# Second mixer of a two-layer decoder on 8 cores: values beside ones as stationary operand, memory heads first, the causal mask as a matmul, smaller rings for the sample's steps

## The chip, the cores and the metric

The kernel runs on the 8 cores of one Trainium2 chip. Each core takes one of 8 prompts (2048 rows) and 16 of 128 sample sequences (8 new rows each, 2048 past rows in a paged cache); the cores exchange nothing. The metric is the device time in microseconds (us) of the slowest core. The granted clock of TensorE is given as a share: 1.00 is 2.4 GHz, 0.50 is 1.2 GHz.

## The reference

Two layers. Layer 0 mixes by causal pooling, layer 1 by attention with forgetting; both add a 4-head cross-attention into 256 memory rows, then an output projection and a SwiGLU block. Layer 1's mixer, which is what changes:

```python
z = rmsnorm(h, g_mix[1]) @ w_in[1]
z_tok, z_mem = z[..., :512], z[..., 512:]
q = rmsnorm(z_tok.reshape(B, S, 8, 64), g_fox_q[0])
s = einsum('bqhd,bkhd->bhqk', q, k) * 64 ** -0.5
s = s + (f_q[..., :, None] - f_k[..., None, :])      # cumulative log-forget values
p = softmax(where(k_pos <= q_pos, s, -inf))
tok = einsum('bhqk,bkhd->bqhd', p, v)                # 8 heads of 64
qm = rmsnorm(z_mem.reshape(B, S, 4, 128), g_mem_q[1])
mo = mem_attention(qm, mem_k[1], mem_v[1])           # 4 heads of 128, 256 memory rows
h = h + concatenate([tok, mo], -1) @ w_out[1]
```

The prompt attends to its own 2048 rows, each sample sequence to 2048 cached rows (gathered by page) and its 8 new ones.

## The kernel before

The program is five instruction streams written out by hand, one per engine (`pe`, `act`, `dve`, `pool`, `sp`), joined by semaphores. Activations lie transposed, features on partitions and rows as columns: four prompt tiles of 512 rows (0 to 3) and the sample's tile of 128 (4). The order is: loads, memory keys and values, mixer 0, SwiGLU 0 (`ffn(0)`), the shared keys and values (`project`, `keys`), mixer 1, SwiGLU 1 (`ffn(1)`).

Mixer 1 runs over the tiles J = 0 to 3. A tile has: the norm; `in_proj` (64 matmuls with 512 columns, and one for the square sums of each head pair, L429); the attention; the memory heads (`mem_scores` L457, values and sums L470 and L475); `out_proj` (64 matmuls, L631).

The attention of a tile goes over 8 heads, and in each over the key blocks kc = 0 to 4J+3 of 128 keys, 320 blocks in all. The last four of a head are diagonal: there only 512, 384, 256 and 128 of the query columns count. A block is one score matmul (L840: 64 rows, up to 512 columns), an exponential on ScalarE that writes the tile `PT` (L1188), for a diagonal block a multiplication of its 128 x 128 corner with a triangle on GpSimd (L1801), and the value matmuls. Those take `PT` as the stationary operand, 128 columns of it at a time, and stream 64 values and a one (L860: 65 columns, up to four per block), so that the result has rows on partitions and its last column is the sum of the weights. VectorE divides by it (L1609, L1613) into `otok`, TensorE transposes `otok` back at the end of the tile (L880, 16 transposes), and ScalarE and VectorE copy that to `X1`. TensorE issues the scores two blocks ahead of the values.

The sample is worked off in 144 steps (`STEPS`: for each of 16 sequences, eight of kind "f", 256 cached rows each, and one of kind "m", the memory). They are cut into `slot()` calls, 146 on each engine, spread over the stages: 32 in the shared keys and values, and in each tile one after the norm, three in `in_proj`, one after each memory head and one after every fourth block (80 in the attentions). Slot s of TensorE issues the values of step s-2 (L552, L555), the transposes of the keys of step s (L584) and the scores of step s-1 (L598). VectorE copies the transposes to `KTg` (L1313) and adds the bias into `tmpS` (L1337), ScalarE takes the exponential into `Ps` (L1016), GpSimd gathers keys and values from HBM into `Kr` and `Vr` by indirect DMAs (L1688, L1698). `KTg`, `tmpS`, `Ps`, `biasb` and `lfg` have two buffers each, `Kr` and `Vr` three.

A wait of an engine holds up everything behind it on that engine. Banks of PSUM are given in turn: 0 to 4 (`ALL`) for scores, transposes and memory heads, 6 and 7 (`LONG`) for the sums of a head.

Of the kernel before, what the change touches and what calls it, by code (L numbers as in the profile page):

```python
# [18 lines left out]
BPC = DB // NB  # L19
# [125 lines left out]
def build_program(nphys=NPHYS, known=None):  # L145
# [64 lines left out]
    masks_b = sb("masks_b", [128, 128], BF16)  # L210
# [73 lines left out]
    Vp = [sb("Vp%d" % i, [128, 4, 8, 65], BF16, a) for i in range(4)]  # L284
    lfgs = [sb("lfg%d" % i, [128, 16, 8], F32, a) for i in range(2)]
    Ps = [sb("Ps%d" % i, [128, 192], BF16, a) for i in range(2)]
# [10 lines left out]
    otok = sb("otok", [128, 4, 8, 64], BF16, [place["xk"] + 4096])  # L297
# [86 lines left out]
    RS = Slots(2)  # L384

# [25 lines left out]
    def pe(e):  # L411
# [113 lines left out]
        def slot():  # L525
# [3 lines left out]
            if kind == "f" and j == 0:  # L529
                kb = ("fb", b)  # L530
                bk = B.take(ALL, kb)
                w.wait_ge(*B.empty(kb))
                w.wait_ge(*T.at("cum", b))
                e.matmul(bk[:, 0:8], lhsT=cst[:, C_GE:C_GE + 128], rhs=lfgs[b % 2][:, 15, :], start=True, stop=True).then_inc(*B.full(kb))
            n = s - 2
            kind, b, j = step(n)
            P, V = Ps[n % 2], Vr[n % 3]
            if kind:
                w.wait_ge(*p_ready(n))
                w.wait_ge(T.sem("vr%d" % (n % 3)), 16 * (n // 3 + 1))  # L540
# [34 lines left out]
            n = s  # L575
            if step(n)[0]:
                kt = ("tr", n)
                B.take(ALL, kt)
                w.wait_ge(*B.empty(kt))
                w.wait_ge(T.sem("kr%d" % (n % 3)), 16 * (n // 3 + 1))  # L580
                for c in range(4):
                    for r in range(2):
                        o = (c * 2 + r) * 128
                        tr = e.transpose(B.tb(kt)[:, o:o + 128], Kr[n % 3][:, r, c * 128:(c + 1) * 128], ident_b)  # L584
                tr.then_inc(*B.full(kt))
# [7 lines left out]
            if kind == "f":  # L593
                w.wait_ge(*T.at("qbd", 7))
                for r in range(3 if j == 7 else 2):
                    for c in range(4):
                        o = (r * 4 + c) * 16
                        mm = e.matmul(bk[:, o:o + 16], lhsT=KTs[:, c, :] if r == 2 else KTg[n % 2][:, c, r, :],  # L598
                                      rhs=qbd[:, c, b, :], start=True, stop=True)
                mm.then_inc(*B.full(ks))  # L600
            elif kind == "m":
                w.wait_ge(*B.drained(("ip", 1, 4, 7)))
                for mc in range(2):
                    for h in range(4):
                        o = (mc * 4 + h) * 8
                        mm = e.matmul(bk[:, o:o + 8], lhsT=KTg[n % 2][:, h, mc, :], rhs=qms1[:, h, b * 8:(b + 1) * 8],
                                      start=True, stop=True)
                mm.then_inc(*B.full(ks))

        def out_proj(l, i):  # L610
            n = TILES[i][1]
            cat = CAT[(l, i)]
            for c in range(8):
# [3 lines left out]
                for kk in range(8):  # L617
                    if kk < 4:
# [209 lines left out]
        for J in range(4):  # L828
# [4 lines left out]
            def scores(J, h, kc):  # L833
# [6 lines left out]
                e.matmul(bk[:, nq0:512], lhsT=KTp[kc // 4][hp, c, (kc % 4) * 128:(kc % 4 + 1) * 128],  # L840
                         rhs=qT[hp, c, nq0:512], start=True, stop=True).then_inc(*B.full(key))

            blocks = BLOCKS[J]
            scores(*blocks[0])
            scores(*blocks[1])
            for k, (_, h, kc) in enumerate(blocks):
# [6 lines left out]
                acc = B.t(ka)[:, 0:260].rearrange("p (q e) -> p q e", q=4)  # L853
                nq0 = max(0, kc - 4 * J)
                if kc >= 4 * J:
                    w.wait_ge(*T.at("mask", (J, h, kc)))
                else:
                    w.wait_ge(*B.drained(("at", J, h, kc)))
# [10 lines left out]
            mem_scores(1, J, 0)  # L869
            for tp in range(2):  # L870
                key = ("ot", J, tp)
                B.take(ALL, key)
                w.wait_ge(*B.empty(key))
                for t2 in range(2):
                    tq = tp * 2 + t2
                    for c in range(4):
                        o = (t2 * 4 + c) * 128
                        w.wait_ge(*B.drained(("ac", J, 2 * c)))
                        w.wait_ge(*B.drained(("ac", J, 2 * c + 1)))
                        tr = e.transpose(B.tb(key)[:, o:o + 128],  # L880
                                         otok[:, tq, 2 * c:2 * c + 2, :].rearrange("p a d -> p (a d)"), ident_b)
                tr.then_inc(*B.full(key))
            mem_prompt(1, J)
# [24 lines left out]
    def act(e):  # L908
# [96 lines left out]
        def slot():  # L1005
# [4 lines left out]
            P = Ps[n % 2]  # L1010
            if kind and n >= 2:
# [991 lines left out]
```

## Time and profile before

| what | value |
|---|---|
| median of 3 runs | 2669.36 us (2669.11 to 2681.46) |
| profiled execution, its own time | 2673.76 us |
| its span, slowest core | 2671.5 us |
| spans of the 8 cores | 2648.4 to 2671.5 us |
| PE, ACT, DVE, POOL busy | 80%, 29%, 37%, 17% of the span |

PE is TensorE, ACT ScalarE, DVE VectorE, POOL GpSimd. All times within the program are counted from the start of the span of core 0, the slowest. Mixer 1 lies between 1367 and 2137 us.

### The profile page before, as it was taken

How to read it: one execution, taken by the hardware profiler on the slowest of the kernel's cores; microseconds unless marked ns; L12 is line 12 of the kernel's file. 1: busy time of each engine (PE TensorE's matmuls, PEld its weight loads, DVE VectorE, ACT ScalarE, POOL GpSimd, SP SyncE). 2: the span in 40 equal slices, each digit the busy share in tenths (PEclk: the TensorE clock that was granted, in tenths of full speed). 3: DMA queues.
4: the chain of work that ended last, by engine and by line, in shares of the span. 5: the costliest groups of instructions: out<-in, count | busy, mean ns of one | idle time of the engine just before them, and what ended most of it. 6: DMA issues, size and time to landing. Idle time of an engine off the chain costs nothing.

```text
span 2671.5 us, 43446 instructions; the slowest of 8 cores (2648.4 to 2671.5 us)
## 1 busy us (share of the span) xinstructions
PE 2149.8 (80%) x15144; PEld 1122.7 (42%) x15144; DVE 980.5 (37%) x1945; ACT 763.6 (29%) x1567; POOL 457.2 (17%) x582
## 2 busy tenths in 40 slices
PE   4433666699999998666676787898799899999998
PEld 3122222244444443333334354455355544444445
DVE  1311333354324445444433323223322344433445
ACT  1212433340111011322234343444454441111012
POOL 0012000200000001121224252344244200000000
PEclk9655778799999999666675857656755799999999
DMA  8166000232133105354465364466666342123103
GB/s 216 56 104 87 1 0 1 32 55 37 21 48 48 25 1 89 59 92 90 90 112 81 57 90 72 67 95 97 85 101 97 57 64 32 23 41 48 24 1 135
DMA packets 130346, 168.90 MB, mean 63 GB/s; under 512 B 12140, under 2 KB 73708, under 8 KB 130139
## 3 DMA queue, kind: packets, MB, share of 16 engines
q0 software_dynamic: 115328, 134.39, 35.0%
q1 hardware_dynamic: 14811, 31.74, 3.3%
q8 instruction: 131, 2.15, 0.3%
q14 instruction: 76, 0.62, 0.1%
HBM read 278.90 MB, written 20.51 MB: 112 GB/s over the span
## 4 chain that ended last, share of the span: by engine, by line
PE 66%; issue 10%; ACT 9%; DVE 7%; DMA 5%; POOL 2%; ACTq 0%; DVEq 0%; SPq 0%; POOLq 0%; another core or an unknown queue 0%
PE bank L652 24%; PE bank L668 12%; PE bank L631 4%; PE bank L443 4%; PE bank L778 4%; PE bank L840 3%; PE bank L584 3%; PE bank L860 3%; DMA mks<-cmk 2%; DMA stg<-xp 2%; PE bank L421 2%; ACT PT L1188 2%; PE bank L552 2%; ACT rstd L930 1%; ACT xn L941 1%
## 5 line engine op out<-in xcount | busy, mean ns | idle before, releaser
L652 PE MATMUL bank<-xn,wgu 128*128 128x512 bf16 (+1 forms) x3520 | 654.1, 348 | 2.7 <-DVE xn L1229 2.5
L652 PEld LDWEIGHTS bank<-xn,wgu 128*128 128x128 bf16 x3520 | 316.4, 98 | 337.2 <-issue 6.6
L1282 DVE TENSOR_TENSOR hT<-bank,hT 128x512 f32<-128x512 f32 (+1 forms) x560 | 327.5, 607 | 118.4 <-PE bank L631 60.1
L1039 ACT ACTIVATE sg<-bank 128x512 f32<-128x512 f32 (+1 forms) x220 | 117.0, 533 | 800.5 <-PE bank L652 797.4
L668 PE MATMUL bank<-aT,wdn 128*128 128x512 bf16 (+1 forms) x1760 | 329.4, 348 | 1.2 <-DVE hT L1282 0.8
L1371 DVE TENSOR_TENSOR aT<-bank,sg 128x512 bf16<-128x512 f32 (+1 forms) x220 | 134.0, 611 | 483.9 <-PE bank L652 482.7
L668 PEld LDWEIGHTS bank<-aT,wdn 128*128 128x128 bf16 x1760 | 157.4, 98 | 169.6 <-issue 6.9
L1698 POOL DMA_INDIRECT Vr<-cv,idx x128 | 123.0, 961 | 491.5 <-PE bank L555 238.8
L1188 ACT ACTIVATE PT<-bank,biasJ 128x512 bf16<-128x512 f32 (+1 forms) x320 | 186.8, 617 | 61.2 <-PE bank L840 29.2
L1313 DVE COPY KTg<-bank 128x1024 bf16<-128x1024 bf16 x144 | 99.1, 688 | 264.1 <-PE bank L584 259.4
L840 PE MATMUL bank<-qT,KTp 64*128 64x512 bf16 (+1 forms) x320 | 171.5, 541 | 0.1
L1658 POOL DMA_DIRECT2D wgu<-w_gu x44 | 38.9, 890 | 702.8 <-PE bank L668 455.8
L860 PE MATMUL bank<-Vp,PT 128*128 128x65 bf16 x1088 | 117.0, 241 | 46.1 <-POOL PT L1801 36.1
L552 PE MATMUL bank<-Ps,Vr 128*64 128x8 bf16 x2048 | 76.2, 191 | 81.2 <-ACT Ps L1016 48.5
L1688 POOL DMA_INDIRECT Kr<-ck,idx x128 | 123.3, 963 | 86.2 <-PE bank L584 44.3
L860 PEld LDWEIGHTS bank<-Vp,PT 128*128 128x128 bf16 x1088 | 67.6, 120 | 166.4 <-issue 162.6
L584 PE MATMUL bank<-cb,Kr 128*128 128x128 bf16 x1152 | 132.9, 287 | 0.0
L1016 ACT ACTIVATE Ps<-tmpS 128x128 bf16<-128x128 f32 (+1 forms) x128 | 40.4, 316 | 287.5 <-DVE tmpS L1337 157.9
L552 PEld LDWEIGHTS bank<-Ps,Vr 128*64 128x64 bf16 x2048 | 66.0, 142 | 100.7 <-issue 94.9
L778 PE MATMUL bank<-wkv,xk 128*128 128x512 bf16 x256 | 96.7, 535 | 9.6 <-DVE xk L1229 4.6
L584 PEld LDWEIGHTS bank<-cb,Kr 128*128 128x128 bf16 x1152 | 98.9, 129 | 4.6
L443 PE MATMUL bank<-xn,w0in 128*128 128x512 bf16 (+1 forms) x320 | 78.8, 392 | 16.6 <-DVE xn L1229 15.5
(235 smaller groups left out, 2219.6 us busy)
## 6 DMA issues: line engine op xcount, KB each, us to landing
wgu<-w_gu POOLq DMA_DIRECT2D x44, 512.0 KB, 8.6
wdn<-w_down POOLq DMA_DIRECT2D x10, 1024.0 KB, 14.7
stg<-xp SPq DMA_DIRECT2D x16, 512.0 KB
y_p<-stg SPq DMA_DIRECT2D x16, 512.0 KB
wmkv<-w_mkv POOLq DMA_DIRECT2D x4, 1024.0 KB, 33.5
mks<-cmk POOLq DMA_DIRECT2D x16, 256.0 KB, 4.2
mvs<-cmv POOLq DMA_DIRECT2D x16, 256.0 KB, 4.3
vrp<-stg SPq DMA_DIRECT2D x16, 256.0 KB
```

The source lines that it names most:

```text
L443: mm = e.matmul(bk[:, 0:n], lhsT=wt[:, kk, c * 128:(c + 1) * 128], rhs=X[:, kk, 0:n], start=kk == 0, stop=kk == 7)
L552: e.matmul(bk[hh * 64:(hh + 1) * 64, c * 8:(c + 1) * 8], lhsT=src, rhs=P[:, o:o + 8], start=j == 0 and r == 0 and h < 2, stop=r == 2, skip ...
L584: tr = e.transpose(B.tb(kt)[:, o:o + 128], Kr[n % 3][:, r, c * 128:(c + 1) * 128], ident_b)
L652: mm = e.matmul(bk[:, 0:n], lhsT=wgu[s][:, kk, half, jj * 128:(jj + 1) * 128], rhs=xn[i][:, kk, :], start=kk == 0, stop=kk == 7)
L668: mm = e.matmul(bk[:, 0:n], lhsT=wd[:, jj, c * 128:(c + 1) * 128], rhs=aT[i][:, jj, :], start=jj == 0, stop=jj == nj - 1)
L778: mm = e.matmul(bk[:, 0:m], lhsT=x[:, kk, cs], rhs=wt[:, kk, :], start=kk == 0, stop=kk == 7)
L840: e.matmul(bk[:, nq0:512], lhsT=KTp[kc // 4][hp, c, (kc % 4) * 128:(kc % 4 + 1) * 128], rhs=qT[hp, c, nq0:512], start=True, stop=True).the ...
L860: mm = e.matmul(acc[:, tq, :], lhsT=PT[PTS[(J, h, kc)]][:, tq * 128:(tq + 1) * 128], rhs=Vp[kc // 4][:, kc % 4, h, :], start=kc == 0 and t ...
L1188: e.activation(out=PT[PTS[(J, h, kc)]][:, nq0:512], in_=B.t(key)[:, nq0:512], func=AF.Exp, scale=0.125, bias=biasJ[:, kc, h:h + 1]).then_i ...
L1282: e.tensor_tensor(out=hT[i][:, c, :], in0=B.t(key)[:, 0:n], in1=hT[i][:, c, :], op=ALU.add).then_inc(*B.drain(key))
L1371: e.tensor_tensor(out=aT[i][:, 2 * jb + jj, :], in0=B.t(key)[:, 0:n], in1=sg[SGS[(l, j, i)]][:, 0:n], op=ALU.mult).then_inc(*B.drain(key))
L1688: e.indirect_dma_start(out=Kr[n % 3][:, :, :].rearrange("p r f -> p (r f)"), out_offset=None, in_=ck, in_offset=bass.IndirectOffsetOnAxis( ...
```

## The change

1. The value matmul is turned round. `Vp` holds for each pair of heads 64 values, 64 ones, 64 values; a window of 128 columns of it (`value_weights`) is the stationary operand, and the exponentials stream past it with up to 512 columns, one matmul per block. The result has features on partitions; half of its partitions hold the sum, 64 times. There is no `otok` and no transpose back. ScalarE takes the reciprocal of the sum (`den`: logarithm, then exponential), VectorE multiplies into `X1` (`divide`).
2. The mask: a diagonal block gets one more matmul (identity times `later_b`, 128 columns, 0 or -1e9) into the scores' bank. GpSimd's multiplication is gone.
3. `mem_scores` and `mem_prompt` of a tile come ahead of its attention.
4. The sample's steps: `Vr` has two buffers, `KTg`, `tmpS`, `Ps`, `biasb` and `lfg` one; the values of step s are loaded in GpSimd's slot s, no longer in slot s-1; TensorE's slot has the transposes last; VectorE's slot has the bias ahead of the copy to `KTg`.

```diff
-    Vp = [sb("Vp%d" % i, [128, 4, 8, 65], BF16, a) for i in range(4)]
+    Vp = [sb("Vp%d" % i, [128, 4, 4, 3, 64], BF16, a) for i in range(3)]
...
-    Vr = [sb("Vr0", [128, 2, 512], BF16, [place["mvb0"]])] + [sb("Vr%d" % i, [128, 2, 512], BF16, a) for i in (1, 2)]
-    KTg = [sb("KTg%d" % i, [128, 4, 2, 128], BF16, a) for i in range(2)]
+    Vr = [sb("Vr0", [128, 2, 512], BF16, [place["mvb0"]]), sb("Vr1", [128, 2, 512], BF16, a)]
+    KTg = sb("KTg", [128, 4, 2, 128], BF16, a)
...
+    def value_weights(kc, h):
+        pair = Vp[kc // 4][:, kc % 4, h // 2, :, :].rearrange("p a d -> p (a d)")
+        return pair[:, (h % 2) * 64:(h % 2) * 64 + 128]
...
+                if diagonal:
+                    w.wait_ge(*T.at("later", 0))
+                    mm = e.matmul(bk[:, nq0:nq0 + 128], lhsT=ident_b, rhs=later_b[:, :], start=False, stop=True, skip_group_check=True)
+                mm.then_inc(*B.full(key))
+            mem_scores(1, J, 0)
+            mem_prompt(1, J)
             blocks = BLOCKS[J]
...
-                for tq in range(nq0, 4):
-                    mm = e.matmul(acc[:, tq, :], lhsT=PT[PTS[(J, h, kc)]][:, tq * 128:(tq + 1) * 128],
-                                  rhs=Vp[kc // 4][:, kc % 4, h, :], start=kc == 0 and tq == nq0, stop=kc == 4 * J + tq,
-                                  skip_group_check=True)
+                mm = e.matmul(B.t(ka)[:, nq0:512], lhsT=value_weights(kc, h), rhs=PT[PTS[(J, h, kc)]][:, nq0:512],
+                              start=kc == 0, stop=kc == 4 * J + 3, skip_group_check=True)
...
+            def den(h):
+                e.activation(out=rstds[s][lo:lo + 64, :], in_=B.t(ka)[64 - lo:128 - lo, :], func=AF.Ln, scale=1.0).then_inc(*T.inc("oln", (J, h)))
+                e.activation(out=rstds[s][lo:lo + 64, :], in_=rstds[s][lo:lo + 64, :], func=AF.Exp, scale=-1.0).then_inc(*T.inc("rstd", u))
...
         def load_values(n):
-            if kind and n >= 3:
-                w.wait_ge(*values_done(n - 3))
+            if kind and n >= 2:
+                w.wait_ge(*values_done(n - 2))
...
-            load_values(s + 1)
+            load_values(s)
             load_keys(s + 3)
...
-            e.memset(Vp[i][:, :, :, 64:65], 1.0)
+            e.memset(Vp[i][:, :, :, 1, :], 1.0)
```

TensorE of the kernel before, tile 0, from the last projection on: scores and values of the first head, then the first lines of a slot.

```order
L443 MATMUL bank<-X_143,w1in 128x512 x8
L429 MATMUL bank<-sq_64,cb 128x512
L429 MATMUL bank<-sq_65,cb 128x512
L840 MATMUL bank<-qT,KTp_124 128x512
L840 MATMUL bank<-qT,KTp_124 128x384
L840 MATMUL bank<-qT,KTp_124 128x256
L860 MATMUL bank<-Vp_128,PT_148 128x65 x4
L840 MATMUL bank<-qT,KTp_124 128x128
L860 MATMUL bank<-Vp_128,PT_149 128x65 x3
L840 MATMUL bank<-qT,KTp_124 128x512
L860 MATMUL bank<-Vp_128,PT_150 128x65 x2
L840 MATMUL bank<-qT,KTp_124 128x384
```

TensorE of the kernel after at the same place (L465 and L478 are the memory heads, L849 the scores, L853 the mask, L870 the values); the three other memory heads with their slots are left out.

```order
L451 MATMUL bank<-X_139,w1in 128x512 x8
L437 MATMUL bank<-sq_65,cb 128x512
L437 MATMUL bank<-sq_66,cb 128x512
L465 MATMUL bank<-qm_140,mkT_60 128x512 x4
L478 MATMUL bank<-Pm_141,mvb_62 128x512 x2
...
L849 MATMUL bank<-qT,KTp_125 128x256
L853 MATMUL bank<-later_b,cb 128x128
L870 MATMUL bank<-PT_143,Vp_129 128x512
L849 MATMUL bank<-qT,KTp_125 128x128
L853 MATMUL bank<-later_b,cb 128x128
L870 MATMUL bank<-PT_144,Vp_129 128x384
```

The memory heads have moved ahead of the scores, a block's up to four value matmuls of 65 columns have become one with as many columns as the block has queries, and each diagonal block has its mask matmul.

ScalarE in tile 0, two heads further on, before:

```order
L1188 ACTIVATE PT_150<-bank,biasJ 128x256
L1188 ACTIVATE PT_151<-bank,biasJ 128x128
L1188 ACTIVATE PT_148<-bank,biasJ 128x512
L1188 ACTIVATE PT_149<-bank,biasJ 128x384
L1016 ACTIVATE Ps_134<-tmpS_166 128x128
```

and after (L1182 is the block's exponential, L1010 that of the slot):

```order
L1182 ACTIVATE PT_145<-bank,biasJ 128x256
L1182 ACTIVATE PT_146<-bank,biasJ 128x128
L1193 ACTIVATE rstd_63<-bank 64x512
L1195 ACTIVATE rstd_63<-rstd_63 64x512
L1182 ACTIVATE PT_143<-bank,biasJ 128x512
L1182 ACTIVATE PT_144<-bank,biasJ 128x384
L1010 ACTIVATE Ps<-tmpS 128x128
```

Two operations per head stand now between the exponentials of its last block and those of the next head's first.

## Rows read from the trace of the kernel before

**Rows 1.** The page: busy time by engine; clock and DMA in 40 slices.

```profile
PE 2149.8 (80%) x15144; PEld 1122.7 (42%) x15144; DVE 980.5 (37%) x1945; ACT 763.6 (29%) x1567; POOL 457.2 (17%) x582
...
PEclk9655778799999999666675857656755799999999
```

**Rows 2.** Windows, the attentions of tiles 0 to 3: length, busy, clock, DMA share, GB/s.

```profile
1407.00:1455.00 48.00, 35.37 (x404) 23.06 (x405) 13.62 (x39) 18.27 (x41) 28.08 (x48) 0.50 0.53 78
1531.00:1622.00 91.00, 77.62 (x848) 47.46 (x849) 23.93 (x71) 40.79 (x81) 43.68 (x64) 0.50 0.58 87
1704.00:1839.00 135.00, 119.45 (x1280) 71.93 (x1282) 32.90 (x94) 63.65 (x122) 58.46 (x80) 0.50 0.62 92
1913.00:2091.00 178.00, 164.98 (x1768) 99.39 (x1768) 42.63 (x121) 86.13 (x161) 76.24 (x99) 0.50 0.74 106
```

**Rows 3.** Waits of TensorE between 1375 and 2140 us: total, times, longest.

```profile
PE bank L860 <- POOL PT L1801: 36.1, 37, 3.0
```

**Rows 4.** Timeline of TensorE, tile 2: one slot, then full blocks.

```profile
1771.39 0.38 PE L552 MATMUL bank<-Ps,Vr 128*64 128x8 bf16 x8
...
1772.05 1.03 PE L584 MATMUL bank<-cb,Kr 128*128 128x128 bf16 x8
1772.87 0.41 PE L598 MATMUL bank<-qbd,KTg 128*128 128x16 bf16 x8
1773.21 0.60 PE L840 MATMUL bank<-qT,KTp 64*128 64x512 bf16 x1
1773.75 0.40 PE L860 MATMUL bank<-Vp,PT 128*128 128x65 bf16 x4
...
1776.70 0.38 PE L552 MATMUL bank<-Ps,Vr 128*64 128x8 bf16 x8
```

**Rows 5.** Windows of the same form: `in_proj` with slots, memory heads.

```profile
1383.00:1400.00 17.00, 13.41 (x124) 6.35 (x124) 5.34 (x9) 9.18 (x17) 3.73 (x4) 0.98 0.55 80
1843.00:1860.00 17.00, 11.47 (x167) 7.05 (x165) 6.17 (x15) 9.45 (x18) 6.63 (x7) 0.96 0.64 96
```

**Rows 6.** Timeline of TensorE, tile 0's projection at 0.50.

```profile
1375.60 7.31 PE L443 MATMUL bank<-X,w1in 128*128 128x512 bf16 x14
1382.71 0.63 PE L429 MATMUL bank<-sq,cb 128*128 128x512 bf16 x1
```

**Rows 7.** Groups of ScalarE and VectorE: busy, mean ns, idle before.

```profile
L1188 ACT ACTIVATE PT<-bank,biasJ 128x512 bf16<-128x512 f32 x224 | 146.5, 682 | 47.0 <-PE bank L840 21.9 <-PE bank L860 16.6 <-DVE biasJ L1599 4.8
...
L1188 ACT ACTIVATE PT<-bank,biasJ 128x512 bf16<-128x512 f32 (+1 forms) x320 | 186.8, 617 | 61.2 <-PE bank L840 29.2
...
L1016 ACT ACTIVATE Ps<-tmpS 128x128 bf16<-128x128 f32 x81 | 25.0, 309 | 184.8 <-issue 103.0 <-DVE tmpS L1337 81.8
...
L975 ACT ACTIVATE rstd<-rstd 128x512 f32<-128x512 f32 x12 | 7.6, 630 | 1.1
L973 ACT ACTIVATE rstd<-bank 128x512 f32<-128x512 f32 x12 | 7.2, 596 | 1.5 <-PE bank L475 1.4
...
L1259 DVE TENSOR_TENSOR X<-bank,rstd 128x512 bf16<-128x512 f32 x12 | 8.3, 691 | 27.6 <-ACT rstd L975 22.8 <-issue 4.8
```

**Rows 8.** A window with much DMA, at the start of tile 3's attention.

```profile
1920.00:1925.00 5.00, 5.00 (x62) 3.05 (x62) 1.15 (x3) 2.59 (x5) 2.02 (x2) 0.50 1.34 168
```

**Rows 9.** The page: GpSimd's gathers of values; DMA issues with KB and us to landing.

```profile
L1698 POOL DMA_INDIRECT Vr<-cv,idx x128 | 123.0, 961 | 491.5 <-PE bank L555 238.8
...
wgu<-w_gu POOLq DMA_DIRECT2D x44, 512.0 KB, 8.6
...
mvs<-cmv POOLq DMA_DIRECT2D x16, 256.0 KB, 4.3
```

**Rows 10.** Timeline of TensorE, tile 0: transposes of `otok`.

```profile
1455.75 1.91 PE L880 MATMUL bank<-cb,otok 128*128 128x128 bf16 x16
1457.46 1.06 PE L457 MATMUL bank<-qm,mkT 128*128 128x512 bf16 x2
```

**Rows 11.** Groups of VectorE: filling 1024 columns with a constant.

```profile
L1569 DVE MEMSET qbd<- 128x1024 bf16 x1 | 0.9, 912 | 0.2 <-issue 0.2
```

More of the change, by code:

```diff
@@ L574, in slot @@
                 mm.then_inc(*B.full(ko))
[L575 to L585, printed above, removed]
             n = s - 1
@@ L605, in slot @@
                         o = (mc * 4 + h) * 8
-                        mm = e.matmul(bk[:, o:o + 8], lhsT=KTg[n % 2][:, h, mc, :], rhs=qms1[:, h, b * 8:(b + 1) * 8],
+                        mm = e.matmul(bk[:, o:o + 8], lhsT=KTg[:, h, mc, :], rhs=qms1[:, h, b * 8:(b + 1) * 8],
                                       start=True, stop=True)
                 mm.then_inc(*B.full(ks))
+            n = s
+            if step(n)[0]:
+                kt = ("tr", n)
+                B.take(ALL, kt)
+                w.wait_ge(*B.empty(kt))
+                w.wait_ge(T.sem("kr%d" % (n % 3)), 16 * (n // 3 + 1))
+                for c in range(4):
+                    for r in range(2):
+                        o = (c * 2 + r) * 128
+                        tr = e.transpose(B.tb(kt)[:, o:o + 128], Kr[n % 3][:, r, c * 128:(c + 1) * 128], ident_b)
+                tr.then_inc(*B.full(kt))
         def out_proj(l, i):
@@ L839, in scores @@
                 nq0 = max(0, kc - 4 * J) * 128
-                e.matmul(bk[:, nq0:512], lhsT=KTp[kc // 4][hp, c, (kc % 4) * 128:(kc % 4 + 1) * 128],
-                         rhs=qT[hp, c, nq0:512], start=True, stop=True).then_inc(*B.full(key))
+                diagonal = kc >= 4 * J
+                mm = e.matmul(bk[:, nq0:512], lhsT=KTp[kc // 4][hp, c, (kc % 4) * 128:(kc % 4 + 1) * 128],
+                              rhs=qT[hp, c, nq0:512], start=True, stop=not diagonal, skip_group_check=True)
+                if diagonal:
[4 more added lines that the diff above has]
+            mem_prompt(1, J)
             blocks = BLOCKS[J]
@@ L868, in pe @@
                     slot()
[L869 to L883, printed above, removed]
             if J == 3:
@@ L1009, in slot @@
             kind, b, j = step(n)
-            P = Ps[n % 2]
-            if kind and n >= 2:
-                w.wait_ge(*values_done(n - 2))
+            P = Ps
+            if kind and n >= 1:
+                w.wait_ge(*values_done(n - 1))
             if kind == "f":
@@ L1195, in act @@
                     block(*blocks[k + 2])
+                if k > 2 and blocks[k - 2][2] == 4 * J + 3:
+                    den(blocks[k - 2][1])
                 if k % 4 == 3:
                     slot()
-            exps(1, J, 0)
-            w.wait_ge(*B.filled(("ot", J, 0)))
-            w.wait_ge(*B.filled(("ip", 1, J, 7)))
-            e.copy(out=X1[:, 0:4, 0:256].rearrange("p c (q t) -> p q c t", q=2),
-                   in_=B.tb(("ot", J, 0))[:, :].rearrange("p (q c t) -> p q c t", q=2, c=4)).then_inc(*B.drain(("ot", J, 0)))
-            mem_prompt(1, J)
+            den(7)
         slot()
@@ L1556, in keys @@
                 w.wait_ge(*B.drained(("kc", i, t)))
-                for k in range(2):
-                    e.tensor_copy(out=biasbs[k][:, 16, :], in_=nfnew[:, :])
+                e.tensor_copy(out=biasb[:, 16, :], in_=nfnew[:, :])
             if q % 2:
@@ L1793, in pool @@
                 gu_weights(1, 1)
[L1794 to L1807 removed]
+            for h in range(4):
+                slot()
+            for k in range(len(BLOCKS[J])):
                 if k % 4 == 3:
                     slot()
[L1810 to L1811 removed]
         w.wait_ge(*B.filled(("op", 1, 3, 7)))
```

178 lines of the change are left out of this document (86 added, 92 removed).

## The prediction

> **What bounds the kernel now.** I read the page first, then windows cut along the stages, then the waits of TensorE, then its timeline. The page shows TensorE busy for 80% of the span, no other engine over 37%, and a slice row in which the granted clock is 9 tenths in the SwiGLU stages and 5 to 8 in mixer 1 [rows 1]. So TensorE sets the end, at two speeds. The windows say where the slow speed lies: the four attentions take 48 + 91 + 135 + 178 = 452 us, and through all of them the clock is 0.50, though TensorE is busy for 397 of those 452 [rows 2]. What is idle, 55 us, is to two thirds the wait of a value matmul for GpSimd's mask (36.1 us between 1375 and 2140 us) [rows 3]. The timeline shows the steady period: a slot of 1773.21 - 1771.39 = 1.82 us, then four blocks in 1776.70 - 1773.21 = 3.49 us, 0.87 us each, of which 0.54 is the score matmul and 0.33 the four value matmuls [rows 4]. In between is nothing to take out: in this stage only the matmuls' own time and the clock can move the end.
>
> **The change at the old clock (0.50).** A matmul of 512 columns takes 0.43 to 0.44 us there: the 16 of two output blocks take 1382.71 - 1375.60 = 7.11 us (the row counts 14, two records are missing) [rows 6], and eight transposes of 128 columns take 0.82 us, 0.10 to 0.11 each [rows 4].
> - A full block becomes 0.43 + 0.43 = 0.86 us against 0.87: nothing. Streaming 512 columns costs more than four times 65 (0.33), and gives it back because the score matmul no longer shows its own weight load (0.54 becomes 0.43).
> - The four diagonal blocks of a head: 1280 columns of scores (1.07), 1280 of values (1.07), four masks of 128 (0.43), in all 2.56 us.
> - So the attentions need 80 x 1.82 (slots) + 192 x 0.86 (full blocks) + 32 x 2.56 (heads' diagonals) = 146 + 165 + 82 = 393 us. I leave 10 us of waits: 403, that is **-49 us**. Nearly all of it is the waits of [rows 3], whose mask goes.
>
> **The change and the clock.** Both sides of the clock are in the rows. The memory heads, slots between them, ran at 0.96 with TensorE busy for 11.5 of 17 us, the projection with its slots at 0.98 with 13.4 of 17 [rows 5]; the attention of tile 3 stays at 0.50 with 165 of 178 [rows 2]. The slots are the same in all three, so it is not they that hold the clock down, and it is not idle time. What differs is what stands between them: there matmuls of 128 rows and 512 columns, here a score matmul on 64 rows and values of 65 columns. After the change every second matmul of the attention is of the first kind, and a tile's memory heads, of that kind only, run directly ahead of it. That makes me expect the attentions at 1.00 for most of their time. I take three quarters, because a TensorE that waits for data now and then may fall back, and half of the columns still stream on 64 rows.
>
> The Trainium skill, "TensorE: Matmul & The Clock Gate", section "Why this matters for your kernels", says that a TensorE kept continuously busy gets its full clock and that idle gaps lose it. Tile 3's attention, 93% busy at 0.50, disagrees. By that rule this change, which makes TensorE hardly busier, would leave the clock where it is and the time at the second case below.
>
> At 1.00 TensorE is no longer the limit of a period (four blocks and a slot): half of 3.44 us for the blocks and half or a little more of the slot's 1.82 us, some 2.8 us. Three others are near:
> - ScalarE: four exponentials of 0.68 and the slot's 0.31 are 3.0, with its wait for the slot's scores about 3.4. Over all 320 blocks the exponentials are 186.8 us, 2.3 per period; with the slot's 0.31 and the two new operations per head, priced by L973 and L975 (32 x 1.23 = 39 us, 0.5 per period), 3.1 us of work per period on the mean [rows 7].
> - DMA: tile 3 moves 106 GB/s over 178/32 = 5.56 us, 0.59 MB per step [rows 2]. At the 168 GB/s of the most loaded stretch that is 3.5 us [rows 8]; by busy share, 0.74 x 5.56, it is 4.1.
> - The two value buffers: below.
>
> I take 3.9 us, between 3.5 and 4.1 but nearer to the share, since eight cores will want it together. Then 80 x 3.9 = 312 us, **-140 us** if the clock is full throughout; with three quarters, 0.25 x 403 + 0.75 x 312 = 335 us, **-117 us**.
>
> **The rest.**
> - The transposes of `otok` go: 1457.46 - 1455.75 = 1.71 us per tile [rows 10], **-7**, at 0.50.
> - `den` and `divide` lie off TensorE's path inside a tile: the head's bank is wanted again two heads later, after at least three blocks and a slot (4.4 us), and the chain is 0.60 + 0.63 on ScalarE and 0.69 on VectorE (L1259's form) [rows 7]. At a tile's end `out_proj` waits for the last head's: with its starts some 2.2 us, behind it only the rest of a slot and three matmuls. **+1.5** each, **+6**. Uncovered it would be +9.
> - The memory heads come after the last head norms, where TensorE waits, so they begin at 0.50 instead of behind dense transposes: **+6** for four. The first value matmul of a tile waited for the first exponentials; now the first memory values do: 0.
> - `out_proj` starts behind an attention; where that ran at 0.50 it begins so (its first dozen matmuls, 0.43 instead of 0.22 each, my guess): 2.5 us a tile, a quarter of 10, **+2.5**.
> - Filling the ones: four fills of 0.91 us on VectorE [rows 11], 3.6 us at the start of the shared keys, partly beside the first projection: **+2**.
> - Tile 3: GpSimd issues four loads of `wgu` (8.6 us to landing each [rows 9]) ahead of slots that now follow at memory-head pace, and a value load is one slot nearer to its use: **+5**, once.
> - Single buffers (`KTg`, `tmpS`, `Ps`, `biasb`): 0. In slot s VectorE's bias needs the exponential that ScalarE took in slot s-1, the copy to `KTg` needs scores that TensorE issues ahead of the transposes it waits for anyway, and ScalarE's exponential waits for values that TensorE issues ahead of the scores it waits for anyway. No wait reaches past its own slot. Behind ScalarE's wait stand the next blocks' exponentials, two of which are done ahead. If I am wrong, it costs the length of the chain, some 2 us per slot, and shows first in the attentions.
>
> Sum: -117 - 7 + 6 + 6 + 2.5 + 2 + 5 = -102 us on the profiled execution's 2673.8: 2571. The median of the runs is 4.4 us lower: **2567 us**; I say 2565.
>
> **The rivals.**
> 1. *Attentions mostly at the full clock*, as above, 2565; its own range is 2510 (3.5 us per period and no falling back: -172 instead of -117) to 2610 (a quarter of the time only). Chance 0.58.
> 2. *The clock stays at 0.50.* For it: half the columns stream on 64 rows as before, and no row shows such a mix. Against it: [rows 5]. Then -49 - 7 + 6 + 6 + 10 + 2 + 5 = -27: 2642. Chance 0.24.
> 3. *The full clock, but the value ring binds.* Two buffers make a loop: values done, issue (0.96 us [rows 9]), landing, values two slots later. A period is half of landing + 1.6 us. With the 4.3 us of a 256 KB load it is 3.0 us, hidden; with the 8.6 us of `wgu` [rows 9] 5.1 us. At 5.1 the attentions take 408 us: 2640. Chance 0.07.
> 4. *The ring makes it slower.* The same loop, with landings of 12 us when eight cores gather at once: 6.8 us per period, 544 us for the attentions, +92, and with the rest about 2770. It decides from a landing of some 9.5 us on, where the period comes to the present 452/80 = 5.65. The loaded stretch of [rows 8], at 168 GB/s, speaks against it. Chance 0.06.
> 5. *The stall only changes its name.* The masks' waits go, but `den`, 1.23 us in front of the next exponentials for 32 heads (39 us), makes TensorE wait at 0.50: the attentions then take 442 us, 2670. Against it: ScalarE is idle for about half of the attentions [rows 2]. Chance 0.05.
>
> **How the numbers follow.** A difference of 0.5%, 13 us, is about what a measurement of this kernel can tell from none. Faster than that: case 1 (0.58), most of 2 (0.20) and 3 (0.07), 0.85. Same: 0.04 of case 2 and case 5, 0.09. Slower: case 4, 0.06. The range has to take in case 2 to reach 0.8: 2510 to 2650.
>
> **What would show it.** Windows over the four attentions: clock near 0.9 on the mean and about 335 us in all would show case 1; clock 0.50 and 400 us case 2. The waits of L870 for GpSimd are gone in any case. If TensorE's slot waits (L560) with VectorE and ScalarE long done, it is the value load: case 3 or 4. ScalarE's share of the attentions should rise from 46% to over 70% in case 1. What would make the prediction wrong is above all the clock: it is worth 90 us, and no row shows this mix of matmuls.

## The result and the profile after

| | before | after |
|---|---|---|
| median of 4 runs each | 2670.55 us (2669.11 to 2681.46) | 2692.03 us (2690.87 to 2692.79) |
| profiled execution, slowest core | [rows 1] | 2692.23 us, span 2690.7 us |
| ratio to before | | 1.0071, 95% interval 1.0044 to 1.0098 |

The change makes the kernel 0.7% slower, some 20 us; I had forecast 2565 us. Runs in which one die was clocked lower than the other are left out of all ratios (not of the medians given as measured), and experiment 8 kept too few others for one. Rows of after are of core 5, its slowest. The page of after, busy time by engine and granted clock in 40 slices, against [rows 1]:

```profile
PE 2221.1 (83%) x14440; PEld 1077.0 (40%) x14440; DVE 991.2 (37%) x1905; ACT 813.6 (30%) x1627; POOL 402.0 (15%) x454
...
PEclk9655777799999999676676857656755699999999
```

TensorE does 704 matmuls less and is busy for 71 us more, and the clock's digits in mixer 1 are within one of what they were. Windows over the four attentions of after, cut as those of [rows 2]:

```profile
1413.00:1458.00 45.00, 41.54 (x390) 20.27 (x389) 14.73 (x34) 26.84 (x55) 16.09 (x18) 0.53 0.67 98
1537.00:1628.00 91.00, 89.43 (x723) 39.08 (x725) 23.86 (x54) 51.24 (x94) 31.73 (x34) 0.51 0.64 95
1710.00:1852.00 142.00, 140.54 (x1111) 60.06 (x1109) 35.59 (x90) 76.03 (x135) 47.50 (x51) 0.51 0.63 92
1933.00:2125.00 192.00, 190.53 (x1467) 80.10 (x1465) 43.64 (x106) 100.51 (x175) 59.78 (x66) 0.50 0.60 89
```

They take 470 us against 452, at a clock of 0.50 to 0.53, and TensorE is busy for 462 of them: the idle time of before is gone, and more than its size has come back as busy time. Where, the timeline shows. First the weight loader (PEld) and the matmuls of two full blocks in tile 3 of after; the columns are start, length, engine, line, and in brackets the idle time before it:

```profile
2014.07 0.10 PEld L870 LDWEIGHTS bank<-PT,Vp 128*128 128x128 bf16 x1 [0.44 <-issue]
2014.07 0.61 PE L870 MATMUL bank<-PT,Vp 128*128 128x512 bf16 x1
...
2014.61 0.10 PEld L849 LDWEIGHTS bank<-qT,KTp 64*128 64x128 bf16 x1 [0.44 <-issue]
2014.61 0.61 PE L849 MATMUL bank<-qT,KTp 64*128 64x512 bf16 x1
2015.15 0.10 PEld L870 LDWEIGHTS bank<-PT,Vp 128*128 128x128 bf16 x1 [0.44 <-issue]
2015.15 0.61 PE L870 MATMUL bank<-PT,Vp 128*128 128x512 bf16 x1
...
2017.85 0.29 PEld L560 LDWEIGHTS bank<-Ps,Vr 128*64 128x64 bf16 x8 [0.44 <-issue]
```

Every matmul starts 0.54 us after the one before it, score and value alike, where 512 columns at this clock take 0.43. The loader is idle for 0.44 us, as long as the previous matmul streams, and only then loads (0.10): no weight load is hidden. A full block takes 1.08 us, not 0.86. Then the diagonal blocks, TensorE alone:

```profile
2021.95 0.61 PE L849 MATMUL bank<-qT,KTp 64*128 64x512 bf16 x1
2022.49 0.29 PE L853 MATMUL bank<-later_b,cb 128*128 128x128 bf16 x1
2022.57 0.63 PE L870 MATMUL bank<-PT,Vp 128*128 128x512 bf16 x1
2023.13 0.50 PE L849 MATMUL bank<-qT,KTp 64*128 64x384 bf16 x1
```

A mask matmul adds 0.08 us (2022.57 - 2022.49), since it shares the turn from 64 to 128 rows with the value matmul behind it. Four of TensorE's waits between 1375 and 2160 us (total, times, longest):

```profile
PE bank L560 <- DVE Ps L1304: 18.9, 6, 7.3
...
PE bank L870 <- ACT PT L1182: 4.6, 4, 2.0
PE bank L639 <- DVE X L1618: 4.4, 3, 2.1
...
PE bank L560 <- DMA Vr<-cv,idx: 3.9, 2, 3.6
```

The 36.1 us of [rows 3] are gone. In the four attentions the wait for exponentials (L870) is nearly all that is left of these; of the slot's 18.9 us (L560) 0.9 us lie there, the rest in `in_proj` and the memory heads. `divide` costs `out_proj` 4.4 us (L639), and value loads held TensorE up twice, for 3.9 us in all. Outside of the attentions something was gained: the stage of shared keys and values, first to last projection, before (core 6) and after:

```profile
1055.00:1350.00 295.00, 190.10 (x1647) 105.06 (x1645) 126.06 (x311) 82.59 (x239) 58.07 (x61) 0.68 0.45 84
```

```profile
1059.00:1344.00 285.00, 186.89 (x1679) 104.42 (x1680) 128.18 (x302) 81.59 (x240) 61.10 (x64) 0.69 0.46 86
```

### The profile page after: what moved, and what is told of

It is laid out like the page before. It is cut to its first block, busy times and chain, and to the rows that moved or that the text cites. A ratio compares the mean times of both kernels' runs of the same rounds, so it can differ in the third digit from the quotient of the medians.

```text
span 2690.7 us, 41764 instructions; the slowest of 8 cores (2661.9 to 2690.7 us)
## 1 busy us (share of the span) xinstructions
PE 2221.1 (83%) x14440; PEld 1077.0 (40%) x14440; DVE 991.2 (37%) x1905; ACT 813.6 (30%) x1627; POOL 402.0 (15%) x454
## 4 chain that ended last, share of the span: by engine, by line
PE 72%; ACT 8%; issue 6%; DVE 6%; DMA 6%; POOL 1%; DVEq 0%; ACTq 0%; another core or an unknown queue 0%; SPq 0%; POOLq 0%
PE bank L660 24%; PE bank L676 12%; PE bank L849 5%; PE bank L870 5%; PE bank L639 5%; PE bank L451 3%; PE bank L786 3%; PE bank L615 3%; DMA mks<-cmk 2%; PE bank L560 2%; DMA stg<-xp 2%; PE bank L429 2%; ACT rstd L924 2%; PE bank L595 1%; PE bank L853 1%
## 5 line engine op out<-in xcount | busy, mean ns | idle before, releaser
L1182 ACT ACTIVATE PT<-bank,biasJ 128x512 bf16<-128x512 f32 (+1 forms) x320 | 195.6, 622 | 126.2 <-PE bank L849 69.5
L870 PE MATMUL bank<-PT,Vp 128*128 128x512 bf16 (+1 forms) x320 | 176.6, 554 | 5.1 <-ACT PT L1182 4.6
L849 PE MATMUL bank<-qT,KTp 64*128 64x512 bf16 (+1 forms) x320 | 170.7, 536 | 2.5 <-DVE X L1264 2.5
L560 PE MATMUL bank<-Ps,Vr 128*64 128x8 bf16 x2048 | 77.1, 192 | 76.0 <-DVE Ps L1304 30.9
L1325 DVE SCALAR_TENSOR_TENSOR tmpS<-bank,biasb 128x128 f32<-128x128 f32 (+1 forms) x128 | 38.0, 297 | 215.8 <-PE bank L595 212.3
L560 PEld LDWEIGHTS bank<-Ps,Vr 128*64 128x64 bf16 x2048 | 66.7, 144 | 116.5 <-issue 113.9
L1010 ACT ACTIVATE Ps<-tmpS 128x128 bf16<-128x128 f32 (+1 forms) x128 | 40.4, 316 | 166.5 <-DVE tmpS L1325 163.7
```

The lines of the kernel that those rows point to most:

```text
L560: e.matmul(bk[hh * 64:(hh + 1) * 64, c * 8:(c + 1) * 8], lhsT=src, rhs=P[:, o:o + 8], start=j == 0 and r == 0 and h < 2, stop=r == 2, skip ...
L849: mm = e.matmul(bk[:, nq0:512], lhsT=KTp[kc // 4][hp, c, (kc % 4) * 128:(kc % 4 + 1) * 128], rhs=qT[hp, c, nq0:512], start=True, stop=not ...
L870: mm = e.matmul(B.t(ka)[:, nq0:512], lhsT=value_weights(kc, h), rhs=PT[PTS[(J, h, kc)]][:, nq0:512], start=kc == 0, stop=kc == 4 * J + 3, ...
L1182: e.activation(out=PT[PTS[(J, h, kc)]][:, nq0:512], in_=B.t(key)[:, nq0:512], func=AF.Exp, scale=0.125, bias=biasJ[:, kc, h:h + 1]).then_i ...
```

## The experiments

Theory R: between a score matmul (weights on 64 rows) and a value matmul (128 rows) the weight load is exposed, and the 64 rows also hold the clock at 0.50. Rival W: a wait of the program that stands ahead of a matmul holds its weight load back, and the records show that as idle time of the loader. In this section rows of before are of core 6; rows of an experiment are of its slowest core, in 1 and 2 of core 5, whose span is 1 and 6 us shorter. The windows quoted run from the first to the last score matmul of tile 3, which in after is 188 us:

```profile
1934.00:2122.00 188.00, 186.66 (x1417) 77.68 (x1416) 42.97 (x105) 99.29 (x173) 59.46 (x64) 0.50 0.60 89
```

and in before 171 us:

```profile
1905.00:2076.00 171.00, 161.22 (x1723) 96.85 (x1722) 41.43 (x117) 85.84 (x158) 73.44 (x95) 0.50 0.74 107
```

**1. After, scores on 128 rows.**

```diff
-mm = e.matmul(bk[:, nq0:512], lhsT=KTp[kc // 4][hp, c, ...], rhs=qT[hp, c, nq0:512], ...
+mm = e.matmul(bk[:, nq0:512], lhsT=KTp[kc // 4][:, c, ...], rhs=qT[:, c, nq0:512], ...
```

> The score matmuls use all 128 rows (the scores of a pair of heads come out added, so the tokens' outputs of mixer 1 differ); the columns, the waits and the order are those of the kernel after, where a full block takes 1.08 us at clock 0.50 instead of my 0.86, because 0.11 us of weight load shows between score and value matmul and again between value and score. Theory R (rows): a weight load is not done beside a matmul that uses another number of rows (64 against 128); then nothing shows here, a full block takes 0.86 us, the attentions lose some 45 us and the time is about 2645 at clock 0.50. Theory W (waits): a wait that stands ahead of a matmul holds its weight load back; then the block stays at 1.08 us and the time at 2692. On the clock: if it is the 64 rows of the scores that keep it at 0.50, it rises here in the attentions and the time comes to 2530 to 2570; if not, it stays at 0.50.

Measured: 2549.31 us, ratio 0.9549 (0.9528 to 0.9570). Window of tile 3, and TensorE in it:

```profile
1849.00:1979.00 130.00, 105.97 (x1426) 60.19 (x1423) 41.44 (x105) 89.82 (x175) 60.10 (x65) 0.95 0.88 130
```

```profile
1951.19 0.38 PE L849 MATMUL bank<-qT,KTp 128*128 128x512 bf16 x1
1951.41 0.38 PE L870 MATMUL bank<-PT,Vp 128*128 128x512 bf16 x1
1951.63 0.38 PE L849 MATMUL bank<-qT,KTp 128*128 128x512 bf16 x1
1951.84 0.38 PE L870 MATMUL bank<-PT,Vp 128*128 128x512 bf16 x1
```

The matmuls are 0.21 to 0.22 us apart, the clock is 0.95, and 188 us have become 130. The same instructions, columns and waits, other rows: R holds as a whole. Its two halves are not told apart yet. What this kernel leaves out: a head pair's scores come out added.

**2. Before, with the same edit (L840).**

> The kernel before with the same edit of the scores (128 rows, outputs of mixer 1 differ). Theory R: its block of 0.87 us loses 0.1 to 0.2 us, 2630 to 2650. Theory W: no change, 2670. The clock should stay at 0.50 under either, since the values still have 65 columns.

Measured: 2624.51 us, ratio 0.9839 (0.9817 to 0.9862).

```profile
1879.00:2029.00 150.00, 111.83 (x1726) 77.28 (x1725) 41.48 (x117) 81.73 (x158) 72.63 (x95) 0.76 0.84 121
```

I had been wrong here: the clock rises in the old form too, to 0.58, 0.62, 0.76 and 0.76 in tiles 0 to 3. So the 64 rows of the scores held it down before the change as well. It rises less far than in experiment 1; whether for the values' four matmuls of 65 columns or because TensorE is busy for only 75% of the window is not shown.

**3. After, the value's waits ahead of the next score.** The score two blocks ahead is issued behind `w.wait_ge(*B.drained(("at", J, h, kc)))`, not in front of it.

> The kernel after, in which TensorE waits for a block's exponential ahead of the score matmul that is issued before it, so that no wait stands between the score matmul and the value matmul. Theory W: the value's weight load is hidden, 0.11 us for each of 320 blocks, about 2658. Theory R: the loads stay visible, 2692, or up to 10 us more because the scores are issued later.

Measured: 2693.36 us, ratio 1.0100 (1.0082 to 1.0118). The loader, ahead of a value matmul with no wait in front of it:

```profile
2011.59 0.10 PEld L870 LDWEIGHTS bank<-PT,Vp 128*128 128x128 bf16 x1 [0.44 <-issue]
```

Its 0.44 us of idleness is still there, and nothing moves: W falls.

**4. After, in pairs: two scores, then two values.**

```diff
-                if k + 2 < len(blocks):
+                if k % 2 == 0 and k + 2 < len(blocks):
                     scores(*blocks[k + 2])
+                    scores(*blocks[k + 3])
```

> The kernel after, with the attention's matmuls in pairs: two scores, two values, so that the number of rows changes half as often; every matmul keeps its wait. Theory R: half of the visible weight loads go, 0.11 us for each of 320 blocks, about 2658. Theory W: 2692.

Measured: 2663.22 us, ratio 0.9984 (0.9973 to 0.9995).

```profile
2007.90 1.03 PE L849 MATMUL bank<-qT,KTp 64*128 64x512 bf16 x2
2008.87 1.04 PE L871 MATMUL bank<-PT,Vp 128*128 128x512 bf16 x2
2009.84 1.03 PE L849 MATMUL bank<-qT,KTp 64*128 64x512 bf16 x2
2010.80 1.04 PE L871 MATMUL bank<-PT,Vp 128*128 128x512 bf16 x2
2011.77 0.38 PE L560 MATMUL bank<-Ps,Vr 128*64 128x8 bf16 x8
```

A pair takes 0.97 us, 0.43 + 0.54: one exposed load for two matmuls. Four blocks take 3.87 us, not 4.32. So it is the turn that costs, and a change of order alone takes back what the change had lost: 23 us by the ratios, less than the forecast 34.

**5. After, zero-padded.** The sum is kept whole: `qB` holds the odd heads' queries with rows 0 to 63 zero, `qT` gets zeros in rows 64 to 127 once these are copied.

```diff
+                    e.memset(qB[0:64, :, :].bitcast(F32), 0.0).then_inc(*T.inc("qz", i))
+                    e.tensor_copy(out=qB[64:128, :, :], in_=qT[64:128, :, :]).then_inc(*T.inc("qc", i))
...
+                    e.memset(qT[64:128, :, :].bitcast(F32), 0.0).then_inc(*T.inc("qpad", i))
...
-                              rhs=qT[hp, c, nq0:512], ...
+                              rhs=(qB if h % 2 else qT)[:, c, nq0:512], ...
```

> The changed kernel with the whole computation kept, and its score matmuls on 128 rows: the queries of the odd heads are copied to a tile whose rows 0 to 63 are zeros, and rows 64 to 127 of the query tile, once copied, are zeroed, both by VectorE during the memory heads, so that each score matmul takes the keys of a head pair on 128 rows and adds zeros for the other head. Theory R (the score matmuls' 64 rows expose the weight load at each turn between a score and a value matmul and hold the clock at 0.50): the attentions go as in e1_rows128, with mean clocks of 0.87 or more, and the copy and the two memsets per tile, some 3 us of VectorE, lie beside four memory heads of some 5 us each: 2550 to 2560 us. If the zeros came late for the first score of a tile, each tile would add 2 to 4 us: 2565. If e1's gain came of the other sums in its probabilities and not of the rows, 2690.

Measured: 2567.57 us, ratio 0.9558 (0.9420 to 0.9696); tile 3:

```profile
1866.00:1999.00 133.00, 106.90 (x1417) 60.28 (x1418) 41.60 (x105) 89.22 (x171) 58.60 (x64) 0.94 0.84 125
```

Its wide interval takes in experiment 1. The padding costs 3 us in this window, and the gain does not hang on what is summed.

**6. After, everything in the blocks on 64 rows.**

```diff
-                c, hp = h // 2, slice((h % 2) * 64, (h % 2) * 64 + 64)
+                c, hp = h // 2, slice(0, 64)
-                    mm = e.matmul(bk[:, nq0:nq0 + 128], lhsT=ident_b, rhs=later_b[:, :], ...
+                    mm = e.matmul(bk[:, nq0:nq0 + 128], lhsT=ident_b[0:64], rhs=later_b[0:64, :], ...
-                mm = e.matmul(B.t(ka)[:, nq0:512], lhsT=value_weights(kc, h), rhs=PT[...][:, nq0:512],
+                mm = e.matmul(B.t(ka)[:, nq0:512], lhsT=value_weights(kc, h)[0:64], rhs=PT[...][0:64, nq0:512],
```

> The changed kernel with score, mask and value matmuls of the own heads all on rows 0 to 63, so that no turn between two kinds of weights is left; the sums run over half of the keys and over even heads alone, which changes the output and no count of matmuls, columns or waits. Theory R has two halves that this tells apart. If the exposed weight load is the cause and the low clock only follows from the idle 0.1 us after each matmul, the gaps go and the clock rises: attentions as in e1_rows128, 2550 us. If 64 rows themselves hold the clock down, the matmuls close up to 0.43 us start to start at a clock of 0.50 (0.86 us for a full block in place of 1.08), the four attentions go from some 457 us to some 365, and the kernel takes 2600 us. If the load is exposed wherever kinds alternate, rows or not, nothing moves: 2690.

Measured: 2634.47 us, ratio 0.9828 (0.9729 to 0.9927). Window of tile 3, then its loader and its matmuls:

```profile
1896.00:2061.00 165.00, 163.11 (x1421) 86.33 (x1420) 43.48 (x105) 99.57 (x175) 59.44 (x64) 0.51 0.70 102
```

```profile
2034.04 0.15 PEld L849 LDWEIGHTS bank<-qT,KTp 64*128 64x128 bf16 x1 [0.28 <-issue]
2034.47 0.15 PEld L870 LDWEIGHTS bank<-PT,Vp 64*128 64x128 bf16 x1 [0.28 <-issue]
```

```profile
2034.04 0.63 PE L870 MATMUL bank<-PT,Vp 64*128 64x512 bf16 x1
2034.47 0.63 PE L849 MATMUL bank<-qT,KTp 64*128 64x512 bf16 x1
2034.90 0.63 PE L870 MATMUL bank<-PT,Vp 64*128 64x512 bf16 x1
```

This separates the halves. Without turns the matmuls are 0.43 us apart and the loads (0.15) lie under them, yet the clock stays at 0.51 though TensorE is busy for 99% of the window. So the exposed load is worth 188 - 165 = 23 us in tile 3, and the rows, by way of the clock, 165 - 130 = 35. Over all four tiles, cut in the same way, after takes 43 + 88 + 139 + 188 = 458 us, this kernel 35 + 77 + 120 + 165 = 397 and experiment 1 324: 61 us for the turns, 73 for the clock. The 365 us that I expected here were too few, and 397 is what the prediction had added up for its old clock (393).

**7. After, the mask on GpSimd again** (as L1801 of before, no L853).

> The changed kernel with the causal mask back on GpSimd (one multiply of 128x128 probabilities per diagonal block, ahead of its value matmul) and no mask matmul. It prices the mask matmuls against the waits that they removed. 128 mask matmuls of 128 columns take 0.11 us each at a clock of 0.50, 14 us, and up to 0.29 us with their own exposed weight loads, 37 us. If TensorE then waits for GpSimd as before (36 us): 2692 - 14 + 36 = 2714 us at the one end, 2691 at the other. If the masks are hidden now, because TensorE is slower on the blocks than before: 2655 to 2678 us.

Measured: 2700.29 us, ratio 1.0088 (1.0053 to 1.0123).

```profile
PE bank L873 <- POOL PT L1810: 26.0, 30, 3.6
```

The wait is back with 26.0 us, and the 128 mask matmuls, some 10 us, are saved. The time lies in the band for a wait that comes back (2691 to 2714), and the difference to after within the intervals: by itself this part is worth little, at most the 16 us that these two make.

**8. Before, with the rings and the slot of after** (part 4 of the change alone).

> The kernel before with only the sample's buffers and slot order of the changed kernel: one lfg, Ps, KTg, tmpS and biasb in place of two, two value buffers in place of three, their load one step later, transposes behind the scores in a slot. It tells whether the 10 us that the changed kernel gained ahead of the tiles (kv projections 295.3 to 285.0 us), and the 2 to 5 us in each in_proj, come of this part: if so its kv stage takes 285 us, in_proj of tiles 0 and 2 drops by 3 to 4 us, and the kernel, its attentions as before, takes 12 to 18 us less than before: 2655. If the smaller rings cost in the attentions what my fourth rival said, 2690 or more. If neither, 2670, and the gain comes of the other layout of the keys' and values' stores.

Its profiled execution took 2634.47 us and another 2633.49; without a ratio this was not enough, so the same kernel was timed again (experiment 13). The forecast of 2655 was too small a gain.

**9. After, memory heads behind the attention.**

```diff
-            mem_scores(1, J, 0)
-            mem_prompt(1, J)
             blocks = BLOCKS[J]
...
+            mem_scores(1, J, 0)
+            mem_prompt(1, J)
             if J == 3:
```

> The changed kernel with the memory heads behind the attention, as in the kernel before. If the order pays for nothing in itself, the cold start of out_proj goes (four stages of 18.4 us back to 14.1 in three, 13 us less), the memory heads start cold instead (some 5 us per tile more), and the in_proj of the next tile loses what it had gained (9 us more): 2690 to 2700 us. If the order is where the change loses, 2665.

Measured: 2667.64 us, ratio 0.9976 (0.9944 to 1.0008). `out_proj` of tile 1 in after, then here:

```profile
1629.00:1648.00 19.00, 16.89 (x69) 7.08 (x67) 7.53 (x16) 1.58 (x3) 1.56 (x2) 0.78 0.29 41
```

```profile
1619.00:1633.00 14.00, 13.63 (x64) 5.98 (x61) 7.56 (x17) 0.63 (x2) 1.73 (x2) 1.00 0.44 71
```

The second case came true, the order is where the change loses: the place ahead of the attention costs 25 us (1.0071 - 0.9976, give or take 11). Of it 11 us are `out_proj`, 18, 19 and 18 us in tiles 0 to 2 against 16, 14 and 14 here. Another 9 lie ahead of tile 3's attention: from the end of tile 2's, without `out_proj`, after takes 85 - 18 = 67 us, this kernel 72 - 14 = 58, and TensorE waits there 3.6 us for a value load, which here it does not. The rest is not placed. In this form the attention of tile 3 takes 189 us at 0.50, no more and no less than after: memory heads directly ahead of it do not warm it.

**10 and 11. Experiment 5, the memory heads' halves first in `out_proj`; then also scores three blocks ahead.**

```diff
-                for kk in range(8):
+                order = (4, 5, 6, 7, 0, 1, 2, 3) if l == 1 and i != 4 else range(8)
+                for kk in order:
```

> e5_padded with out_proj of tiles 0 to 3 adding the memory heads' halves first and the own heads' last, so that seven matmuls of the first channel stand ahead of the wait for the last head's division. If the idle 1 to 2 us at the end of each attention is why out_proj starts at a clock of 0.50 (18.4 us in place of 14), three stages gain some 4 us each and four gaps of 1 us close: 10 to 16 us less than e5_padded, 2555. If the clock was already down before that gap, only the gap closes: 3 to 5 us less.

> e10_out_order with the score matmuls three blocks ahead of the values in place of two. In e5_padded TensorE waited 11 us in tile 3's attention, and some 22 us over the four, for ScalarE's exponentials. If these waits are now the bound, 10 to 20 us less than e10_out_order. If ScalarE's order around the slots sets them, the same within 0.3%.

Measured: 2544.83 us, ratio 0.9519 (0.9455 to 0.9584), and 2549.25 us, ratio 0.9527 (0.9466 to 0.9588). `out_proj` of tile 1 in experiment 5, then in 10:

```profile
1598.00:1618.00 20.00, 16.61 (x70) 6.70 (x67) 7.55 (x16) 1.58 (x3) 1.72 (x2) 0.83 0.29 49
```

```profile
1585.00:1603.00 18.00, 15.54 (x62) 6.37 (x62) 7.66 (x17) 1.70 (x4) 1.72 (x2) 0.91 0.34 52
```

The clock there is 0.91 instead of 0.83, and over tiles 0 to 2 `out_proj` takes 16 + 18 + 16 = 50 us instead of 19 + 20 + 19 = 58. The ratio against experiment 5 is not settled by these intervals. Three ahead shows no gain. Experiment 10 has the lowest ratio of this study, 4.8% under before with the whole computation.

The clock of the attention is not what sets that of `out_proj` behind it. In experiment 4, whose attentions stay at 0.50 to 0.52, tile 2 has

```profile
1836.00:1852.00 16.00, 14.60 (x69) 6.47 (x66) 6.31 (x10) 1.52 (x3) 1.89 (x2) 0.97 0.30 49
```

and in experiment 1, behind an attention at 0.96, the same stage takes 18 us at 0.79. What does set it is not shown.

**12 and 13. Before with only the order inside a slot; experiment 8 once more.** In 12 TensorE's transposes stand last in the slot and VectorE's bias into `tmpS` ahead of its copy to `KTg`; all buffers are those of before.

> The kernel before with only the order inside a slot of the changed kernel, all double buffers and the three value buffers kept: TensorE's eight transposes of a key chunk behind the slot's scores, and VectorE's bias of the scores ahead of its copy of the transposed keys. e8_before_rings, which has this order and the smaller rings, had a span of 2632 us and gained 14 us ahead of the tiles. If the order is what pays, because the exponentials start earlier: 2630 to 2640, kv stage 282. If the smaller rings pay (the value load one slot later takes bandwidth at another time): 2665.

> The kernel of e8_before_rings once more, beside e12_slot_order on one chip and with an interval, which its first measurement has not: 0.988 of before if its profiled execution (2634.47 us) stands for it; equal to e12_slot_order within 0.3% if the order in the slot is the whole of it.

Measured, on one chip: 2634.33 us, ratio 0.9872 (0.9853 to 0.9891), and 2636.47 us, ratio 0.9875 (0.9855 to 0.9895). The longest of ScalarE's waits between 1055 and 2160 us, in before and then in experiment 12:

```profile
ACT Ps L1016 <- DVE tmpS L1337: 294.5, 128, 6.5
```

```profile
ACT Ps L1016 <- DVE tmpS L1318: 167.7, 113, 5.9
```

The two are equal within their intervals, so the order is the gain and the smaller rings cost nothing that can be measured. With the bias ahead of the copy the slot's exponential waits 127 us less, and what stands behind it on ScalarE (the stage's own copies and exponentials) comes earlier. Two of TensorE's waits in the same windows, before and then experiment 12, show that this reaches it:

```profile
PE bank L552 <- ACT Ps L1016: 48.2, 16, 4.6
...
PE bank L429 <- ACT sq L951: 29.7, 33, 2.4
```

```profile
PE bank L552 <- ACT Ps L1016: 30.2, 8, 4.4
...
PE bank L429 <- ACT sq L951: 21.5, 30, 2.3
```

They are 26 us shorter, and the wait for GpSimd's mask 5 us (31.2 to 26.3), of the 34 us gained; 11 us of the gain lie in the stage of shared keys and values (295 to 284 us). The two changes of order, TensorE's and VectorE's, were not tried apart.

## Why the prediction was wrong

The whole change, put together from ratios: the order in the slot -1.3% (experiments 12, 13), the turned values with the mask matmul +1.0% (9 against 13, give or take 0.4), the memory heads' place +1.0% (after against 9). What I had looked for as a gain was a loss, and the one gain was costed at nothing.

- *"A full block becomes 0.43 + 0.43 = 0.86 us ... because the score matmul no longer shows its own weight load"*: **this is the first step that failed.** It takes 0.54 + 0.54 = 1.08. The row I used, [rows 6], has matmuls of 128 rows one behind the other; the 0.54 of a score in [rows 4] was already the sign of a turn between 64 and 128 rows, and I took it for a thing of small values. After the change both matmuls of a block pay it. 192 x 0.22 = 42 us; the diagonals of a head, 3.28 instead of 2.56 us (1.84 for scores with masks, 1.44 for values, summed from start to start between 2021.95 and 2029.53 us), 23 more. With a slot of 1.83 us, 80 x 1.83 + 192 x 1.08 + 32 x 3.28 = 459 us against my 393; busy are 462. Experiments 1, 4 and 6 show the cause. The Trainium skill, "TensorEngine Tiling (Array Packing)", section "Key Properties", says that changing the tiling mode, not just the tile, drains TensorE; the loader's 0.44 us of idleness at each turn, and its absence in experiment 6, agree. That a change between 64 and 128 rows is such a change of mode is a reading of mine; the runs show its cost, not its mechanism.
- *"That makes me expect the attentions at 1.00 for most of their time"*: **this failed too, and is the larger part.** The clock stayed at 0.50 to 0.53. The step from 403 to 335 us rested on it, 68 us; by experiments 1 and 6 the clock is worth 73, the turns 61. I had named what spoke against it (half the columns on 64 rows) and given it 0.24. I put the low clock down to the 65-column values as much as to the 64 rows; experiments 1, 2 and 6 show that the rows do it, in both kernels: in tile 3 0.50 with them, 0.95 and 0.76 without.
- What the prediction takes from the Trainium skill, "TensorE: Matmul & The Clock Gate", section "Why this matters for your kernels", that a TensorE kept continuously busy gets its full clock, disagrees with these rows as it did with [rows 2]: tile 3 of after is 99% busy at 0.50, where it was 93%. Experiment 6, without a gap, shows the same. I was right that idle time did not hold the clock down; that value matmuls of 128 rows and 512 columns would lift it did not follow.
- *At 1.00 some 3.9 us per period, 312 us*: about right, as experiment 1 shows once the clock is up. Its four windows, at 0.85 to 0.96, take 34 + 65 + 95 + 130 = 324 us, 324 / 80 = 4.05 per period; tile 3's row stands at experiment 1, the others are:

```profile
1406.00:1440.00 34.00, 25.53 (x359) 17.90 (x355) 13.59 (x32) 23.90 (x51) 13.86 (x16) 0.85 0.81 119
1523.00:1588.00 65.00, 51.51 (x700) 30.99 (x698) 21.36 (x51) 46.52 (x91) 29.13 (x32) 0.89 0.81 121
1672.00:1767.00 95.00, 77.40 (x1064) 44.23 (x1065) 33.03 (x87) 67.66 (x131) 45.60 (x49) 0.96 0.86 130
```

- *Single buffers: 0*: right for the buffers. But the order that came with them was missed altogether: I looked only for what it might make wait, never for the wait that it takes away. -34 us (experiment 12).
- *`out_proj` starts behind an attention; where that ran at 0.50 it begins so, 2.5 us a tile*: 4 to 5 us in tiles 0 to 2 (18, 19 and 18 us against 14, 14 and 13 before), nothing in tile 3, and the reason was wrong: experiments 1 and 4 show that the attention's clock does not decide it.
- *`den` and `divide` at a tile's end, +6*: 4.4 us. *Tile 3's loads, +5*: the longest wait for a value load is 3.6 us, up to 1928 us, in the memory heads ahead of that tile.
- Of the rivals, the second (clock at 0.50, 2642) had the right state of the clock and the wrong block; with 65 us more for the blocks, 5 for `out_proj` and 34 less for the slot's order it comes to 2678. The rest to 2692, 14 us, I cannot assign: part of the 25 us of the memory heads' place lies there. The fourth and fifth did not occur: TensorE waits 4.6 us for exponentials and 3.9 us for value loads. The third needs the full clock; in experiment 1, which has most of it, value loads hold TensorE up for 12.9 us in all, so the ring costs a little there and does not bind.

Left open: where the rest of the memory heads' 25 us goes, what sets the clock at the start of `out_proj`, and whether experiment 10 beats 5.

## What to carry to other kernels

Before a matmul's price is taken from a row, see that its neighbours have the same number of rows: alternating 64 and 128 rows laid every weight load of the blocks bare here. If a contraction has only 64 rows and its columns stream for long, try padding the moving operand with zeros to 128: here that is worth 5% of the kernel in the new form, and a copy and two memsets per tile pay for it. And look at an edit's order for waits it removes, not only for those it adds.

## What was not expected of the hardware

- A turn between weights on 64 and on 128 rows costs 0.11 us (0.54 against 0.43 at a clock of 0.50) in either direction; a turn every second matmul costs half (experiment 4).
- TensorE, busy for 99% of 165 us with matmuls of 512 columns on 64 rows and no gap between them, was granted 0.51 (experiment 6); the same stretch on 128 rows, busy for 82%, 0.95 (experiment 1).
- Four matmuls of 65 columns and one of 512, all on 128 rows, came between: 0.76 in tile 3, at 75% busy, and 0.58 and 0.62 in tiles 0 and 1 (experiment 2).
